# A mixture-of-experts layer: gate and up weights fetched as separate units, two rows to a partition, and the norm's gain moved into the tokens

## The edit

Gate and up become separate units: units 0 to 3 hold w_gate, units 4 to 7 w_up. A partition takes two neighbouring rows of 512, which lie together in memory (4 KB), so a unit is one transfer of 512 KB instead of two of 256 KB with 2 KB to a partition. A unit of w_down is also one transfer of whole rows (4 KB) instead of two halves. TensorE now does all of gate before up; the number of products is the same. The token columns must match the pairs of rows, so cross-attention writes the normed tokens in the order even columns, odd columns, and in the same instruction multiplies by the gain, which is loaded as a row for every partition. The gain leaves the weights: the router's weights are used as loaded (their rows paired likewise), the scaling pass in routing's staging is gone, and the high and low parts in the experts' stage are a plain copy and a plain subtraction.

```diff
@@ xattn, SyncE
-            sp.dma_start(wr[:, :, 0:GROUPS], ins["w_grp"][0].rearrange("(k p) n -> p k n", p=P)).then_inc(wr_in, 16)
-            sp.dma_start(wr[:, :, GROUPS:], ins["w_rt"][0].rearrange("(k p) n -> p k n", p=P)).then_inc(wr_in, 16)
+            sp.dma_start(gain3[:], ins["g_ffn"].broadcast_to((P, D))).then_inc(gain3_in, 16)
+            paired = lambda w: ins[w][0].rearrange("(j p s) n -> p j s n", p=P, s=2)
+            by_pair = wr[:].rearrange("p (s j) n -> p s j n", s=2)
+            for s in range(2):
+                sp.dma_start(by_pair[:, s, :, 0:GROUPS], paired("w_grp")[:, :, s]).then_inc(wr_in, 16)
+                sp.dma_start(by_pair[:, s, :, GROUPS:], paired("w_rt")[:, :, s]).then_inc(wr_in, 16)
@@ xattn, VectorE
-                    dve.tensor_scalar(h3_sb[:], xb[:], r3[:], None, ALU.mult).then_inc(h3_done, 1)
+                    in_pairs = lambda ap: ap.rearrange("p (m s) -> p m s", s=2)
+                    dve.scalar_tensor_tensor(h3_sb[:].rearrange("p (s m) -> p m s", s=2), in_pairs(xb[:]), r3[:],
+                                             in_pairs(gain3[:]), ALU.mult, ALU.mult).then_inc(h3_done, 1)
...
-            gain = keep.cols[:, COLS["g_ffn"]:COLS["g_ffn"] + KD]
-            dve.tensor_tensor(wr[:], wr[:], gain.unsqueeze(2).broadcast_to((P, KD, W)), ALU.mult).then_inc(wr_ready, 1)
@@ the source of a gate or up unit
-def gate_up_source(ins, expert, k):
-    return [ins[w][0, bass.ds(expert, 1), k * P:(k + 1) * P, :].rearrange("e p n -> (e p) n") for w in ("w_gate", "w_up")]
+def gate_up_source(ins, expert, u):
+    weight, j = ("w_gate", "w_up")[u // PAIRED], u % PAIRED
+    rows = ins[weight][0, bass.ds(expert, 1), 2 * P * j:2 * P * (j + 1), :]
+    return rows.rearrange("e (p s) n -> (e p) (s n)", s=2)
@@ routing
-                for half, source in enumerate(gate_up_source(ins, 0, k)):
-                    sp.dma_start(staged.raw[:, k, half * DE:(half + 1) * DE], source).then_inc(staged_in[k], 16)
+                sp.dma_start(staged.raw[:, k], gate_up_source(ins, 0, k)).then_inc(staged_in[k], 16)
...
-                act.activation(staged.raw[:, k], staged.raw[:, k], ACT.Copy, scale=gain).then_inc(scaled, 1)
-                act.wait_ge(scaled, k + 1)
                 act.activation(staged.hi[:, k], staged.raw[:, k], ACT.Copy).then_inc(staged_hi, 1)
@@ moe, SyncE
-                for half, source in enumerate(gate_up_source(ins, expert, k)):
-                    sp.dma_start(raw[:, b, half * DE:(half + 1) * DE], source).then_inc(raw_in[b], 16)
+                sp.dma_start(raw[:, b], gate_up_source(ins, expert, k)).then_inc(raw_in[b], 16)
...
-                    for half in range(2):
-                        cols = slice(half * 512, (half + 1) * 512)
-                        sp.dma_start(raw[:, staging(GU + k), cols],
-                                     w_down[0, bass.ds(own, 1), k * P:(k + 1) * P, cols].rearrange("e p n -> (e p) n")
-                                     ).then_inc(raw_in[staging(GU + k)], 16)
+                    sp.dma_start(raw[:, staging(GU + k)],
+                                 w_down[0, bass.ds(own, 1), k * P:(k + 1) * P, :].rearrange("e p n -> (e p) n")
+                                 ).then_inc(raw_in[staging(GU + k)], 16)
@@ moe, TensorE
-                    for half in range(2):
-                        cols = slice(half * DE, (half + 1) * DE)
-                        mm = product(pe, bank[:, 2 + 2 * b + half], xT_hi[b][:, k], xT_lo[b][:, k],
-                                     w_hi[:, k, cols], w_lo[:, k, cols], k == 0, k == GU - 1)
+                    for s in range(2):
+                        k, cols = s * PAIRED + u % PAIRED, slice(s * DE, (s + 1) * DE)
+                        mm = product(pe, bank[:, 2 + 2 * b + u // PAIRED], xT_hi[b][:, k], xT_lo[b][:, k],
+                                     w_hi[:, u, cols], w_lo[:, u, cols],
+                                     (u % PAIRED, s) == (0, 0), (u % PAIRED, s) == (PAIRED - 1, 1))
@@ moe, ScalarE and VectorE
-                act.activation(w_hi[:, u], raw[:, b], ACT.Copy, scale=gain(u) if u < GU else 1.0).then_inc(hi_done, 1)
+                act.activation(w_hi[:, u], raw[:, b], ACT.Copy).then_inc(hi_done, 1)
...
-                if u < GU:
-                    dve.scalar_tensor_tensor(w_lo[:, u], raw[:, b], gain(u), f32(w_hi[:, u]),
-                                             ALU.mult, ALU.subtract).then_inc(lo_done, 1)
-                else:
-                    dve.tensor_tensor(w_lo[:, u], raw[:, b], f32(w_hi[:, u]), ALU.subtract).then_inc(lo_done, 1)
+                dve.tensor_tensor(w_lo[:, u], raw[:, b], f32(w_hi[:, u]), ALU.subtract).then_inc(lo_done, 1)
```

More of the change, by code:

```diff
@@ L61 @@
 at = 0
-for name, n in (("g_mix", 8), ("g_out_conv", 4), ("g_out_gmlp", 4), ("g_xattn", 8), ("g_ffn", 8),
+for name, n in (("g_mix", 8), ("g_out_conv", 4), ("g_out_gmlp", 4), ("g_xattn", 8),
                 ("g_v", 4), ("conv_w", 12)):
@@ L111, in __init__ @@
         self.ident = sb("ident", [P, P])
-        self.ones = sb("ones", [P, 2])
+        self.ones = sb("ones", [P, 16])
         self.cols = sb("gain_cols", [P, GAIN_ROWS])
@@ L971, in xattn @@
         h3_sb = sb("h3_sb", [P, D])
+        gain3 = sb("gain_ffn", [P, D])
         h3T = sb("h3T", [P, KD, P])
@@ L975, in xattn @@
         top, shift, total, inv = [sb(n, [P, XHEADS]) for n in ("top", "shift", "total", "inv")]
-        wr_in, wr_ready, half_set = sem("wr_in"), sem("wr_ready"), sem("att_half_set")
+        wr_in, gain3_in, half_set = sem("wr_in"), sem("g_ffn_in"), sem("att_half_set")
         xa_in, xb_in, x2_out, h3_out = [sem(n) for n in ("xa_in", "xb_in", "x2_out", "h3_out")]
@@ L1166, in _ @@
             turn1(0)
-            dve.wait_ge(wr_in, 32)
-            gain = keep.cols[:, COLS["g_ffn"]:COLS["g_ffn"] + KD]
-            dve.tensor_tensor(wr[:], wr[:], gain.unsqueeze(2).broadcast_to((P, KD, W)), ALU.mult).then_inc(wr_ready, 1)
+            dve.wait_ge(gain3_in, 16)
             steps(dve, step)
@@ L1198, in route @@
             def route(j):
-                pe.wait_ge(wr_ready, 1)
+                pe.wait_ge(wr_in, 64)
                 pe.wait_ge(h3T_done, snap(pe, j + 3))
@@ L1256 @@
 GU, DN = KD, DE // P
+PAIRED = KD // 2
 UNITS = GU + DN
@@ L1339, in routing @@
         staged_in = [sem(f"staged_in{k}") for k in range(GU)]
-        scaled, staged_hi, staged_lo = sem("staged_scaled"), sem("staged_hi"), sem("staged_lo")
+        staged_hi, staged_lo = sem("staged_hi"), sem("staged_lo")
         second_ready, ordered, words_ready, words_turned = [sem(n) for n in (
@@ L1384, in _ @@
                     act.activation(grp_exp[:], grp_exp[:], ACT.Exp).then_inc(grp_exped, 1)
-                gain = keep.cols[:, COLS["g_ffn"] + k:COLS["g_ffn"] + k + 1]
-                act.wait_ge(staged_in[k], 32)
-                act.activation(staged.raw[:, k], staged.raw[:, k], ACT.Copy, scale=gain).then_inc(scaled, 1)
-                act.wait_ge(scaled, k + 1)
+                act.wait_ge(staged_in[k], 16)
                 act.activation(staged.hi[:, k], staged.raw[:, k], ACT.Copy).then_inc(staged_hi, 1)
@@ L1620, in moe @@
         block = ctx.enter_context(nc.Block())
-        gain = lambda k: keep.cols[:, COLS["g_ffn"] + k:COLS["g_ffn"] + k + 1]
-        halves = lambda ap: ap.rearrange("p (h n) -> p h n", h=2)
         def word(engine, slot, k=0):
@@ L1670, in arrived @@
         def arrived(i, u):
-            return i * 32 + 32
+            return i * 16 + 16
         def split(i, u):
@@ L1702, in step @@
                         wait_free(k)
-                        sp.sem_inc(raw_in[staging(k)], 32)
+                        sp.sem_inc(raw_in[staging(k)], 16)
                 for k in range(DN):
                     wait_free(GU + k)
-                    for half in range(2):
-                        cols = slice(half * 512, (half + 1) * 512)
-                        sp.dma_start(raw[:, staging(GU + k), cols],
-                                     w_down[0, bass.ds(own, 1), k * P:(k + 1) * P, cols].rearrange("e p n -> (e p) n")
-                                     ).then_inc(raw_in[staging(GU + k)], 16)
+                    sp.dma_start(raw[:, staging(GU + k)],
+                                 w_down[0, bass.ds(own, 1), k * P:(k + 1) * P, :].rearrange("e p n -> (e p) n")
+                                 ).then_inc(raw_in[staging(GU + k)], 16)
             steps(sp, step)
@@ L1769, in gate_up @@
             def gate_up(i, b, last):
-                for k in range(GU):
+                for u in range(GU):
                     if b == 0:
                         if not isinstance(i, int):
-                            pe.wait_ge(lo_done, snap(pe, split(i - 1, k)))
-                    for half in range(2):
-                        cols = slice(half * DE, (half + 1) * DE)
-                        mm = product(pe, bank[:, 2 + 2 * b + half], xT_hi[b][:, k], xT_lo[b][:, k],
```

(4 more changed lines are left out.)

## The program it belongs to

```python
def rmsnorm(x, g):
    xf = x.astype(jnp.float32)
    y = xf * lax.rsqrt(jnp.mean(xf * xf, axis=-1, keepdims=True) + EPS)
    return (y * g.astype(jnp.float32)).astype(x.dtype)
...
def hierarchical_moe(h, w_grp, b_grp, w_rt, b_rt, w_gate, w_up, w_down):
...
    grp_prob = jax.nn.softmax((xt @ w_grp).astype(jnp.float32) + b_grp.astype(jnp.float32), axis=-1)
...
    exp_logits = ((xt @ w_rt).astype(jnp.float32) + b_rt.astype(jnp.float32)).reshape(
        T, N_GROUPS, EXPERTS_PER_GROUP)
...
    def expert_block(args):
        xb, e = args
        return (jax.nn.silu(xb @ w_gate[e]) * (xb @ w_up[e])) @ w_down[e]
...
        x = x + hierarchical_moe(rmsnorm(x, g_ffn[l]), w_grp[l], b_grp[l], w_rt[l], b_rt[l],
                                 w_gate[l], w_up[l], w_down[l])
```

## Where the time went without the edit

| what | value |
|---|---|
| median of 3 runs | 2369.48 us (2367.22 to 2374.71) |
| the profiled execution, span | 2360.9 us |
| PE busy (TensorE matmul) | 2046.6 us, 87% |
| DVE busy (VectorE) | 1201.8 us, 51% |
| ACT busy (ScalarE) | 972.6 us, 41% |
| POOL busy (GpSimd) | 338.5 us, 14% |
| moved by DMA | 416.15 MB, mean 176 GB/s |

### Profiler output for the unedited kernel

One profiled execution on the slowest core, in us unless ns is written; L12 is line 12 of the kernel. 1 busy time (PEld: TensorE's weight loads), 2 busy tenths in 40 slices (PEclk: granted clock), 3 DMA queues, 4 the chain that ended last, 5 costly groups with the idle time before them and its releaser, 6 DMA issues. The chain is left out here.

```text
span 2360.9 us, 33848 instructions
## 1 busy us (share of the span) xinstructions
PE 2046.6 (87%) x9898; PEld 1692.5 (72%) x9900; DVE 1201.8 (51%) x1333; ACT 972.6 (41%) x1201; POOL 338.5 (14%) x467
## 2 busy tenths in 40 slices
PE   6999999999969889999993598999999899898800
PEld 5788888888859778888882477777777777777600
DVE  3644444435325422322226477687656666756446
ACT  3422322312214422223223266676656666656411
POOL 1321111112200000000003101101010101101055
PEclk9999999999989899999996699999999999999955
DMA  4523423223234311221122488799777878977278
GB/s 130 170 72 125 122 84 126 81 99 107 63 118 167 110 54 71 80 98 71 71 79 99 164 296 301 277 357 334 255 270 253 308 270 273 338 240 260 72 284 302
DMA packets 243349, 416.15 MB, mean 176 GB/s; under 512 B 21280, under 2 KB 100688, under 8 KB 243280
## 3 DMA queue, kind: packets, MB, share of 16 engines
q1 hardware_dynamic: 225280, 349.70, 43.6%
q0 software_dynamic: 18000, 65.54, 7.2%
HBM read 356.97 MB, written 58.20 MB: 176 GB/s over the span
## 5 line engine op out<-in xcount | busy, mean ns | idle before, releaser
L1948 DVE SCALAR_TENSOR_TENSOR moe_w_lo<-moe_raw,gain_cols,moe_w_hi 128x1024 fp32r<-128x1024 f32 x264 | 330.5, 1281 | 33.3 <-ACT moe_w_hi L1875 21.5
L1875 ACT ACTIVATE moe_w_hi<-moe_raw,gain_cols 128x1024 fp32r<-128x1024 f32 x264 | 298.3, 1153 | 43.1 <-PE moe_ps L103 42.8
L101 PE MATMUL moe_ps<-moe_w_hi,moe_xT_hi_A 128*128 128x512 f32 x528 | 213.1, 404 | 3.2 <-DVE moe_xT_lo_B L1969 2.5
L363 ACT ACTIVATE w_hi<-w_raw 128x1024 fp32r<-128x1024 f32 x80 | 84.7, 1060 | 312.0 <-PE mix_ps L103 228.4
L103 PE MATMUL moe_ps<-moe_w_hi,moe_xT_lo_A 128*128 128x512 f32 x528 | 210.2, 398 | 0.0
L102 PE MATMUL moe_ps<-moe_w_lo,moe_xT_hi_A 128*128 128x512 f32 x528 | 210.0, 398 | 0.0
L101 PE MATMUL mix_ps<-hT_hi,w_hi 128*128 128x512 f32 x512 | 200.6, 392 | 1.4 <-issue 1.4
L102 PE MATMUL mix_ps<-hT_lo,w_hi 128*128 128x512 f32 x512 | 199.3, 389 | 0.0
L103 PE MATMUL mix_ps<-hT_hi,w_lo 128*128 128x512 f32 x512 | 199.2, 389 | 0.0
L462 DVE TENSOR_TENSOR w_lo<-w_raw,w_hi 128x1024 fp32r<-128x1024 f32 x80 | 99.2, 1243 | 185.2 <-ACT w_hi L363 185.2
L1951 DVE TENSOR_TENSOR moe_w_lo<-moe_raw,moe_w_hi 128x1024 fp32r<-128x1024 f32 x132 | 157.5, 1222 | 62.1 <-ACT moe_w_hi L1875 61.8
(11 more groups left out here) (332 smaller groups left out, 4469.3 us busy)
## 6 DMA issues: line engine op xcount, KB each, us to landing
moe_raw<-in_w_gate_dram SPq DMA_DIRECT2D x264, 256.0 KB, 4.7
moe_raw<-in_w_up_dram SPq DMA_DIRECT2D x264, 256.0 KB, 5.4
moe_raw<-in_w_down_dram SPq DMA_DIRECT2D x264, 256.0 KB, 4.7
w_raw<-in_w_in_dram SPq DMA_DIRECT2D x80, 512.0 KB, 3.8
y_rows<-y_sb_A POOLq DMA_DIRECT2D x34, 512.0 KB, 7.1
xin<-in_x_dram SPq DMA_DIRECT2D x16, 512.0 KB, 4.4
xres<-in_x_dram SPq DMA_DIRECT2D x16, 512.0 KB, 3.4
x<-xres SPq DMA_DIRECT2D x16, 512.0 KB, 2.7
```

Of the source, the lines that this page charges most:

```text
L101: pe.matmul(out, ahi, bhi, start=first, stop=False)
L363: act.activation(out, w_raw[:, u % 2], ACT.Copy).then_inc(hi_done, 1)
L1875: act.activation(w_hi[:, u], raw[:, b], ACT.Copy, scale=gain(u) if u < GU else 1.0).then_inc(hi_done, 1)
L1948: dve.scalar_tensor_tensor(w_lo[:, u], raw[:, b], gain(u), f32(w_hi[:, u]), ALU.mult, ALU.subtract).then_inc(lo_done, 1)
```

## Expected

TensorE was taken to bound the experts' stage, waiting only for gathers. Sooner gathers (12 us) and lighter routing (2 us) summed to about -14 us: 2355 us, range 2328 to 2379 us.

## Measured

Slower: a run takes 1.1% more time than it did.

| | before | changed |
|---|---|---|
| median | 2370.69 us (2367.22 to 2374.71, 4 runs) | 2395.97 us (2388.36 to 2400.26, 4 runs) |
| ratio to before, 95% interval | 1 | 1.0108 (1.008 to 1.0136) |
| the profiled execution, span | 2360.9 us | 2386.8 us |
| PE busy | 2046.6 us | 2055.6 us |
| DVE busy | 1201.8 us | 1209.2 us |

The changed kernel is slower, by 25 us at the median and by 25.9 us between the two profiled executions. ScalarE has 30 us less work, and that bought nothing. TensorE, with the same products to do, was busy for 9.0 us longer.

A forecast was written before the change was run, and what follows sets the result against it.

The forecast's parts named there:

- What bounds the stage: Experts' stage: TensorE is the bound, waiting only for gathers, 49 us in 25 waits; cheaper weight passes count nothing.
- The weights' cost on the DMA engines: Experts' stage: larger packets about 14% cheaper per byte, so 4 KB rows cut DMA share from 82% to about 72%.
- The step that failed: Experts' stage: a gather waiting behind queued weights lands about 0.5 us sooner, 12 us of the 49 over 25 waits.
- The rival named: Experts' stage: token packets wait behind 4 KB, some 75 ns more each; gathers 0.6 us later, about 2390 us; chance 0.18.
- The norm's multiply: Cross-attention: the multiply grows by some 0.5 us for each of 16 tiles, hidden behind products.
- The 2 us expected from ScalarE's lighter staging in routing: Routing: it loses eight ScalarE passes, but VectorE leads there, so 2 us.

## Review

### Why the prediction was wrong

The forecast was 2355 us, 14 us faster, with a range from 2328 to 2379 us; the kernel took 2396 us, 25 us slower.

The main cause of the measured outcome: the new weight transfers (one of 512 KB in packets of 4 KB for each unit, where two of 256 KB in packets of 2 KB were) make the gather of the next slot's tokens land later, at the median 7.8 us after its issue instead of 6.6 for block A. TensorE waits for it, 73.0 us in the experts' stage instead of 54.7, and its clock is low for some microseconds behind such a wait. With the transfers alone put back to two of 256 KB and 2 KB packets, the kernel took 2373.8 us, 1.0013 of before. With the gather moved ahead of the store in GpSimd's program, so that TensorE no longer waits for it, the changed kernel took 2295.0 us and the kernel before 2291.7 us: the gap of 25 us shrank to 3.3.

- **What bounds the stage.** Predicted: TensorE, and only the gathers can move the end; the cheaper passes on VectorE and ScalarE are worth nothing. Right: ScalarE did 30 us less work and only waited longer for TensorE.
- **The weights' cost on the DMA engines.** Predicted: a busy share of 72% after 82%, from 14% less time per byte in the larger packets of q0, the queue of gathers and stores. Measured 76.2%, or 78.3% for the same bytes: a packet of the weights took 164 ns where two had taken 2 x 86 ns, 5% less. The 148 ns of a q0 packet, by which the estimate went, did not carry over.
- **The step that failed.** "If the gather waits behind queued weights, I estimate it lands about 0.5 us sooner", worth -12 us. It landed 1.2 us later at the median. The forecast took one landing time for all gathers and let it follow the mean load. The 13 gathers of block A that TensorE needs late did land 0.5 us sooner (5.9 after 6.4 us on average), and that is worth nothing; the 20 that it waits for meet a burst of weights and landed 1.0 us later (8.0 after 7.0 us). A lower mean share said nothing about the few microseconds in which they meet: the DMA engines were full there in both kernels (shares of 1.04 and 1.03 around one gather each).
- **The rival named.** That queues take turns and a token packet waits behind 4 KB instead of 2 KB, about 2390 us, with a chance of 0.18 for a slower kernel. In direction and size it came close (2396 us), and 0.4 to 0.7 of the 1.08% does go with the packets: kept at 4 KB but issued at the old pace they left the kernel at 1.0054 of before; at 2 KB in whole units it was at 1.0034. The closeness of the number is partly luck. Its terms, 0.6 us for the gather and perhaps 1 us for the store in each of 25 waits, add up to anything from 15 to 40 us; the store was not later (6.7 us after 7.2); and the rival had no term for the pace and none for the clock.
- **The term that was missing.** Half as many issues let SyncE put the units of a burst as little as 0.7 us apart instead of 1.2, just as the gather starts. The two transfers for a unit had been an accidental brake: with 4 KB packets kept and only the old pace restored, the ratio to before fell from 1.0108 to 1.0054. Packets and pace together make 0.95 of the 1.08%.
- **The clock.** The sum priced a wait at its own length. Behind an idle stretch of 1.89 us TensorE's granted clock was 0.51 to 0.54 for some 3 us. For the same products TensorE was busy 9.0 us longer (2055.6 after 2046.6 us), and with 18.3 us more of waits that makes 27.3 us; the stage grew by 25.9. Moving the gathers ahead of the store shortened the stage, between the first and last turn of block A's tokens, from 888.5 to 814.1 us in the kernel before, 74.4 us for 51.0 us of waits, and from 914.4 to 819.4 us in the changed kernel, 95.0 us for 65.8 us of waits. That is about 1.45 us for 1 us of waiting both times, but no fixed rate: with 4 KB packets at the old pace 8.5 us more of waits than before went with a stage 16.9 us longer.
- **The norm's multiply.** Predicted 0.5 us longer for each of 16 tiles, hidden. It was 1.34 us longer (2083 ns after 744), and hidden all the same: all stages up to the experts' grew by 0.9 us. The 2 us expected from ScalarE's lighter staging in routing did not show.

Exactly how the engines choose between the queues is not shown by these runs. The Trainium skill, "DMA: Bandwidth & Descriptors", section "Queues, rings and completion order", says that each engine turns between the queues it has work for, and drains a whole packet of some 9 to 17 descriptors from one before it switches. An estimate by that rule, with the durations of the traces, takes what one transfer gives an engine as one such packet: a unit is 8 rows of 4 KB for an engine, 8 x 164 ns = 1.3 us, where half a unit was 8 x 86 ns = 0.7 us, so a gather that yields its turn once or twice comes 0.6 to 1.2 us later. The landings (7.8 after 6.6 us) agree. The run with whole units of 2 KB packets, where 16 x 89 ns = 1.4 us would stand in the way, landed at 7.2 us and agrees less well, and so does the run with 4 KB packets at the old pace: the same 1.3 us would stand in the way, and it landed at 6.7 us.

### What to carry to other kernels

Where a small transfer gates the engine that bounds the kernel, the bulk stream beside it isn't free even if nobody waits for it. Here larger packets and fewer, denser issues took 5% less of the DMA engines' time per byte and delayed the small transfer. Judge such a change by the landing time of those transfers that are waited for, at the moment of the collision, not by the mean busy share and not by a median over all landings. And cure the cause first: moving the gather ahead of a store in its engine's program was worth 3.4% in the kernel before, three times what was at stake here, and left the two kernels 3.3 us apart, so that the shape of the weight transfers hardly mattered.

### What the hardware showed that was not expected

- A transfer to 64 partitions with 4 KB rows: 217 ns a packet against 164 ns with 128 partitions; used for all weights of the experts' stage, the kernel took 1.042 of before.
- VectorE's multiply of 128 x 1024 float32 whose output alternates between two halves of a row from element to element (sources in order) took 2083 ns, where passes of that size with all operands in order took 1223 ns, and 1281 ns for this same operation (scalar_tensor_tensor) in the weight passes before. The Trainium skill, "Vector Engine (DVE) Microarchitecture Reference", section "Measured stream behaviour on trn2", gives 1.71 ns per column for a destination that hops 4 KB at every element, against 1.05 ns in order; here it is 2083 / 1024 = 2.03 ns for hops of 2 KB, so the trace agrees in direction and is higher.
- 4 KB packets of weights cost hardly less per byte than 2 KB ones: 164 ns against 2 x 86 ns, 5%.
